# Weight blocks in pairs: one 2 MB transfer into one of 7 double slots, in a decoder block on eight cores

## What was changed

The blocks are grouped into units: two neighbours of `ORDER` each (k0 with k1, k2 with k3), gate5 with up5 at the place of gate5, and down5 alone. One transfer fills one double slot of 2 MB (1 MB for a pair of keys) and counts its semaphore once; `arrived` waits for the whole unit, and each block is still multiplied by itself. There are 7 double slots, and a slot is free when the unit's last block in TensorE's order has been multiplied. Down5 goes in its three pieces into the first half of a double slot.

```diff
-SLOTS = 15
+SLOTS = 7
+UNITS, _rest = [], list(ORDER)
+while _rest:
+    _name, _i = _rest[0]
+    if _name[0] == "k":
+        _pair = [(_name, 0), (f"k{int(_name[1]) + 1}", 0)]
+    elif _name == "gate5":
+        _pair = [("gate5", 0), ("up5", 0)]
+    elif _name == f"down{FFN_CHUNKS - 1}":
+        _pair = [(_name, 0)]
+    else:
+        _pair = _rest[0:2]
+    UNITS.append(_pair)
+    _rest = [block for block in _rest if block not in _pair]
 def ring():
-    slots, free = [], [(None, s) for s in range(SLOTS - 1)]
-    for b in range(N_BLKS):
-        free.sort(key=lambda f: -1 if f[0] is None else f[0])
-        before, slot = free.pop(0)
-        slots.append((slot, before))
-        free.append((b, slot))
-        if b == AT["v1", 1]:
-            free.append((b, SLOTS - 1))
+    slots, free = [], [(-1, s) for s in range(SLOTS)]
+    for unit in UNITS:
+        free.sort()
+        freed_by, slot = free.pop(0)
+        slots.append((slot, freed_by))
+        free.append((max(AT[block] for block in unit), slot))
     return slots
+PLACE = {block: (n, j) for n, unit in enumerate(UNITS) for j, block in enumerate(unit)}
-        raw = [sb(f"raw{s}", 8 * s, [P, BLK]) for s in range(SLOTS)]
+        raw = [sb(f"raw{s}", 16 * s, [P, 2, BLK]) for s in range(SLOTS)]
         def arrived(eng, name, i=0):
-            b = AT[name, i]
-            slot = RING[b][0]
-            eng.wait_ge(landed[slot], 16 * (1 + sum(RING[n][0] == slot for n in range(b))))
+            unit = PLACE[name, i][0]
+            slot = RING[unit][0]
+            eng.wait_ge(landed[slot], 16 * (1 + sum(RING[n][0] == slot for n in range(unit))))
...
-                    sp.dma_start(dst[:, :], wstream[STORED.index((name, i))]).then_inc(landed[slot], 16)
+                    first, second = (STORED.index(block) for block in unit)
+                    sp.dma_start(raw[slot][:, :, :], wstream[first:second + 1:second - first].rearrange("b p c -> p b c")
+                                 ).then_inc(landed[slot], 16)
```

More of the change, by code:

```diff
@@ L223, in block_of @@
         def block_of(name, i=0):
-            return raw[RING[AT[name, i]][0]]
+            unit, j = PLACE[name, i]
+            return raw[RING[unit][0]][:, j, :]
         def arrived(eng, name, i=0):
-            b = AT[name, i]
-            slot = RING[b][0]
-            eng.wait_ge(landed[slot], 16 * (1 + sum(RING[n][0] == slot for n in range(b))))
+            unit = PLACE[name, i][0]
+            slot = RING[unit][0]
+            eng.wait_ge(landed[slot], 16 * (1 + sum(RING[n][0] == slot for n in range(unit))))
         def used(eng, name, i=0):
@@ L253, in _, with load @@
         def _(sp):
[L254 to L264, removed]
-                else:
-                    sp.dma_start(dst[:, :], wstream[STORED.index((name, i))]).then_inc(landed[slot], 16)
+            def load(n):
+                unit = UNITS[n]
+                slot, freed_by = RING[n]
+                if freed_by >= 0:
+                    sp.wait_ge(block_used, freed_by + 1)
+                if unit[0][0][0] == "k":
+                    first = int(unit[0][0][1])
+                    sp.dma_start(raw[slot][:, :, 0:BLK // 2], kstream[first:first + 2].rearrange("b p c -> p b c")).then_inc(landed[slot], 16)
+                elif len(unit) == 1:
+                    for m, cs in enumerate((slice(0, 2 * HALF), slice(2 * HALF, 3 * HALF), slice(3 * HALF, 4 * HALF))):
+                        sp.dma_start(raw[slot][:, 0, cs], wstream[STORED.index(unit[0])][:, cs]).then_inc(last_landed[m], 16)
+                else:
+                    first, second = (STORED.index(block) for block in unit)
+                    sp.dma_start(raw[slot][:, :, :], wstream[first:second + 1:second - first].rearrange("b p c -> p b c")
+                                 ).then_inc(landed[slot], 16)
             for n in range(4):
                 sp.dma_start(xt[:, 2 * n:2 * n + 2, :], x_t[:, 2 * n:2 * n + 2, :]).then_inc(xt_landed[n], 16)
[L270 to L274, removed]
+            for n in range(len(UNITS)):
+                load(n)
+                if UNITS[n][0] == ("gb0", 0):
                     sp.wait_ge(ln_rows_zeroed, 1)
@@ L280, in _ @@
                                          ).then_inc((lnw_landed, lnb_landed)[n], 16)
-                if ORDER[b] == ("up1", 1):
+                if UNITS[n][1:] == [("up1", 1)]:
                     used(sp, "vg1", 1)
```

## The program it belongs to

```python
xn = rms_norm(h, norm1_w[l])
proj = xn @ w_in[l] + b_in[l]
u, v, q, k, vg, r, g_lr, gate_a, gate_b = jnp.split(proj, split_points, axis=-1)
ya = chunked_sgu(jax.nn.gelu(u), jax.nn.gelu(v), ...)
gk = jax.nn.log_sigmoid((g_lr @ w_gk2[l] + b_gk[l])) / GLA_GATE_NORMALIZER
yb = gla(q, k, vg, gk, r, gla_norm_w[l])
merged = jax.nn.sigmoid(gate_a) * (ya @ w_branch_a[l]) + jax.nn.sigmoid(gate_b) * (yb @ w_branch_b[l])
h = h + merged @ w_out[l]
xn2 = rms_norm(h, norm2_w[l])
h = h + (jax.nn.silu(xn2 @ w_ffn_gate[l]) * (xn2 @ w_ffn_up[l])) @ w_ffn_down[l]
return rms_norm(h, final_norm_w)
```

## The kernel as it stood

| | |
|---|---|
| time before, median of 2 runs | 255.82 us (255.13 to 256.51) |
| the profiled execution's own time | 256.67 us |
| its span, slowest core | 254.9 us (8 cores: 250.6 to 254.9) |
| TensorE (PE) busy | 217.1 us, 85% of the span |
| weight queue's transfers | 93.5% of the span of 16 DMA engines |
| chain of waits, by engine | PE 62%, DMA 29% |
| a weight block of 1024 KB, issue to landing | 25.7 us median, 70 of them |

### Its profile

The page is one execution under the profiler, slowest core; times in us unless marked ns, Lnnn a source line. Parts: engine busy times, 40 slices in busy tenths (PEclk is TensorE's granted clock), DMA queues, the critical chain, the costliest instruction groups (busy, mean ns, idle before and its releaser), DMA issues.

```text
span 254.9 us, 3419 instructions; the slowest of 8 cores (250.6 to 254.9 us)
## 1 busy us (share of the span) xinstructions
PE 217.1 (85%) x1502; PEld 133.9 (53%) x1502; DVE 49.8 (20%) x107; ACT 53.1 (21%) x87; POOL 13.9 (5%) x28
## 2 busy tenths in 40 slices
PE   0489999999999999999998968989999776647582
PEld 0474443446566446666885645656665355324251
DVE  0284330557403110601011022020100100000002
ACT  2079100764510335010110310013010010003002
POOL 8300070001000000000000000000000000000000
PEclk9999999999999999999999999999999999999999
DMA  7999999999999999999999999999999999999921
GB/s 134 252 312 341 320 346 333 336 345 309 325 354 330 314 343 339 334 342 337 334 325 338 345 327 333 344 335 324 348 334 341 330 343 338 329 334 334 302 95 41
DMA packets 12343, 79.78 MB, mean 313 GB/s; under 512 B 1503, under 2 KB 1787, under 8 KB 3368
## 3 DMA queue, kind: packets, MB, share of 16 engines
q1 hardware_dynamic: 11832, 78.79, 93.5%
q0 software_dynamic: 352, 0.63, 0.9%
q10 hardware_dynamic: 144, 0.13, 0.3%
HBM read 79.29 MB, written 0.26 MB: 312 GB/s over the span
## 4 chain that ended last, share of the span: by engine, by line
PE 62%; DMA 29%; DVE 3%; ACT 2%; issue 2%; DVEq 0%; ACTq 0%; POOLq 0%
PE acc L668 26%; DMA raw<-wstream 26%; PE acc L729 11%; PE acc L832 5%; PE acc L784 5%; DMA ident<-ident_d 3%; PE acc L857 3%; PE acc L771 1%; PE acc L707 1%; PE acc L752 1%; DVE xt L478 1%; PE acc L681 1%; PE acc L722 1%; PE acc L809 1%; PE acc L945 1%
## 5 line engine op out<-in xcount | busy, mean ns | idle before, releaser
L668 PE MATMUL acc<-raw,hw 128*64 128x256 f32 x320 | 35.9, 381 | 3.1 <-DMA raw<-wstream 3.1
L668 PE MATMUL acc<-raw,xn_own 128*64 128x256 f32 x288 | 33.9, 383 | 0.0
L668 PEld LDWEIGHTS acc<-raw,hw 128*64 128x64 f32 x320 | 22.4, 137 | 16.1 <-DMA raw<-wstream 5.4
L668 PE MATMUL acc<-raw,act_t 128*64 128x256 f32 x160 | 19.5, 385 | 10.7 <-DMA raw<-wstream 10.7
L729 PE MATMUL acc<-xt,raw 128*128 128x512 f32 x64 | 28.2, 595 | 0.0
L668 PEld LDWEIGHTS acc<-raw,xn_own 128*64 128x64 f32 x288 | 19.6, 137 | 11.4 <-issue 1.7
L668 PEld LDWEIGHTS acc<-raw,act_t 128*64 128x64 f32 x160 | 11.2, 136 | 18.7 <-DMA raw<-wstream 12.8
L729 PEld LDWEIGHTS acc<-xt,raw 128*128 128x128 f32 x64 | 12.0, 190 | 15.2 <-issue 14.3
L707 PE MATMUL acc<-ident,xt 128*128 128x128 f32 x32 | 6.5, 387 | 10.1 <-DMA ident<-ident_d 9.9
L784 PE MATMUL acc<-raw,xt 128*128 128x512 f32 x32 | 14.3, 594 | 0.0
L832 PE MATMUL acc<-sc_scaled,xr 128*128 128x256 f32 x64 | 14.1, 381 | 0.0
(11 more groups left out here) (201 smaller groups left out, 199.0 us busy)
## 6 DMA issues: line engine op xcount, KB each, us to landing
raw<-wstream SPq DMA_DIRECT2D x70, 1024.0 KB, 25.7
xt<-x_t SPq DMA_DIRECT2D x4, 512.0 KB, 8.6
raw<-kstream SPq DMA_DIRECT2D x4, 512.0 KB, 16.7
raw<-wstream SPq DMA_DIRECT2D x1, 512.0 KB, 32.0
raw<-wstream SPq DMA_DIRECT2D x2, 256.0 KB, 29.0
swt<-sgu_wt POOLq DMA_DIRECT2D x1, 256.0 KB, 12.3
mask_f<-score_mask POOLq DMA_DIRECT2D x1, 128.0 KB, 11.1
out<-y ACTq DMA_DIRECT2D x1, 128.0 KB, 2.5
```

Source lines behind the costliest of these rows:

```text
L668: mm = pe.matmul(dst[h * T:(h + 1) * T, :], lhs(k), w[:, k, h * DV:(h + 1) * DV], start=(first and k == 0), stop=(last and k == 3), skip_g ...
```

## Measured

The kernel now needs 0.81% more time.

| | before | after |
|---|---|---|
| time, median | 255.63 us (12 runs, 255.13 to 256.71) | 258.03 us (13 runs, 256.71 to 259.22) |
| ratio, 95% interval | | 1.0081 (1.0058 to 1.0103) |
| span of the profiled execution, slowest core | 254.9 us | 257.8 us |
| its own time | 256.67 us | 259.63 us |

The kernel became slower by 0.8%: 2.4 us between the medians, 2.1 us (1.5 to 2.6) by the ratio. This is "within 2%", inside the range of 254.5 to 261, and 0.5 us above the 257.5 that were predicted.

A forecast was written before the change was run, and what follows sets the result against it. The prediction took the kernel to be bound by its weight stream from about 200 us on. It summed 255.8 + 1.95 (down4's wait) - 0.3 (fewer completions) = 257.5 us, between 254.5 and 261.

The forecast's parts named there:

- the prediction's main term: At the tail, down4's first half waits for its second, leaving TensorE two blocks and down5 instead of one: plus 1.95 us.
- Fewer completions, minus 0.3 us: Over the whole stream, some 35 fewer transfer completions may win back part of the loss, estimated at 0.3 us.
- The rival, a queue run dry near 50 us: Engines drift over 3.3 us, the queue restarts late: 4 us lost, 261.8 us; chance 0.16 for slower by over 2%.
- tight but not dry: At the front, until the last key is multiplied at 54.8 us, 1.1 MB or 3.3 us of transfers are still queued.
- Up5 beside gate5: Gate5 waits 3 us longer for up5, at no cost: TensorE has that slack and up4 arrives with up5 there.

## Afterwards

### Why the prediction was right, and which of its terms were not

The main cause of the measured outcome is the wait of down4's first half for its second. Both now come in one 2 MB transfer, and when it lands, at the end of a stream that is no later than before (243.4 us both times in the mean of seven cores), TensorE has two blocks to multiply instead of one. That was the prediction's main term, and three runs show it. With down4 alone sent in two transfers again the changed kernel took 256.49 us, 1.0029 of the kernel before. With nothing but this wait added to the kernel before it took 258.57 us, 1.0118. With a wait for both blocks of every pair but gate5 with up5, and single slots and 1 MB transfers kept, it took 257.54 us, 1.0083, where the whole change measured 1.0081. That the sum came within 0.5 us is partly luck: this term was 0.2 us too large, the gain beside it did not come, and what TensorE's clock may cost was left out.

**The size of that term.** The prediction took 1.95 us, the duration of a block's row. At full clock a second block adds 1.72 us: two in one row take 3.67. Neighbouring blocks overlap in the rows, so starts are the better measure: in the kernel before, down5 began 1.78 us after down4's second half, whose row lasts 1.95.

**Fewer completions, minus 0.3 us.** This step failed: the prediction took 0.3 us off for fewer transfers, an estimate that rested on no row, and no run shows it. There were 37 transfers and 592 packets fewer, and the stream went no faster: 335 GB/s between 168 and 200 us on the slowest core after, 336 before. With down4 split again, 36 transfers fewer brought a ratio of 1.0029, not one below 1. The Trainium skill's page "DMA: Bandwidth & Descriptors", section Bandwidth, has a transfer of 1 MB at 341 GB/s and one of 16 MB at 425, both issued from GpSimd on a core whose neighbour is idle, and asks for at least 1 MiB. No gain from 1 MB to 2 MB shows here, where eight cores stream at once. A likely reason, not tested, is that with 24.5 us from issue to landing and 6 us of stream per transfer some four are in the queue, so that the start of one is hidden behind the bytes of another.

**Left out: TensorE's clock in the tail.** With pairs the waits ahead of the last blocks are longer (2.36 and 2.85 us on one core, where single blocks had waited 0.37 to 1.92), and the engine came out of some of them slower. On one core of the changed kernel the last two blocks, after 2.85 us of idling, took 5.12 us at a mean granted clock of 0.66; after 2.36 us they took 3.67 at 1.00. With the one wait at down4 in the kernel before, idle times of 3.0 to 4.5 us brought 5.1 to 6.1 us in seven of eight cores. The Trainium skill's page "TensorE: Matmul & The Clock Gate", Part 1, tells of a clock that is throttled by default and released by activity, and these rows agree: 1.00 ahead of the longer wait, 0.66 behind it. By the ratio the change cost 2.1 us (1.5 to 2.6), and the block alone makes 1.7 of them; the interval leaves up to 0.9 us for the clock and everything else. An attempt to hold the clock with spare matmuls ahead of the last pairs gave 258.79 us, 1.0110 (1.0069 to 1.0150), no better than the change, so what the clock costs in the usual run stays open.

**The rival, a queue run dry near 50 us.** The prediction called the front of the stream tight but not dry, and named a dry queue that costs 4 us as the strongest way to a slower kernel (its 261.8 us for that leaves out the gain of 0.3 us that its own sum counts). No such loss came about, but tight had a price that the prediction put at nothing. Between 54 and 70 us the cores moved 316 GB/s in the mean, where the kernel before had 335, though the DMA engines' busy share stayed at 9; on the slowest core it was 283, some 2.5 us of stream by these figures. It goes with the double slots: with down4 split again the changed kernel had 313 GB/s there and with spare matmuls 316, and the kernel before, with its single slots, had 334 with the one added wait and 336 with a wait for every pair. By the end the lag is not seen in the mean of the cores (the last pair at 243.4 us, as before), and the changed kernel with down4 split has the mean span of the kernel before, 252.0 us, in spite of it. Where it is made up, and whether it sets back the slowest core of some runs, is open.

**Up5 beside gate5.** That gate5 waits for up5 too was predicted to cost nothing. With this placement kept and down4 split, 0.3% is all that remains for it, the slots and the transfers together, and it lies in the spread of the cores and not in their mean.

### What to carry to other kernels

When a stream of weights sets the end and many transfers are already in flight, joining transfers does not make the bytes flow faster, but it makes the last consumer wait for more of them: the end moves by the work on everything that lands with the last byte. Join in the middle if slots or semaphores ask for it, and cut the last transfers small. Where larger slots leave the queue short for a while, read the rate and not only the busy share, which stayed at 9 here while the rate fell. To price such a tail, take the distance between the starts of neighbouring blocks, and ask whether the longer wait leaves the matrix engine's clock where it was.

### What the runs showed of the hardware that was not expected

The granted clock fell to its lower level in one wait for two blocks. The kernel before, with one added wait for both halves of down4, on core 5, in the timeline (x16 is one block):

```profile
234.46 1.95 PE L670 MATMUL acc<-raw,act_t 128*64 128x256 f32 x16 [0.82 <-DMA raw<-wstream]
240.71 6.03 PE L670 MATMUL acc<-raw,act_t 128*64 128x256 f32 x32 [4.30 <-DMA raw<-wstream]
246.56 1.91 PE L947 MATMUL acc<-raw,act_t 128*64 128x256 f32 x16
```

and the same core in stretches (us from:to, length, busy time of TensorE, its weight loads and three other engines, granted clock, DMA share, GB/s):

```profile
232.00:236.00 4.00, 3.18 (x30) 1.88 (x28) 0.00 (x0) 0.00 (x0) 0.00 (x0) 1.00 1.01 324
236.00:240.00 4.00, 0.41 (x4) 0.00 (x0) 0.00 (x0) 0.00 (x0) 0.00 (x0) 0.84 0.85 260
240.00:245.00 5.00, 4.29 (x20) 2.69 (x22) 0.00 (x0) 0.00 (x0) 0.00 (x0) 0.50 0.11 43
```

0.50 is 1.2 of 2.4 GHz. It had been 1.00 until the wait and fell within it (0.84 in the mean from 236 to 240 us), and the two blocks took 6.03 us, 2.4 us more than at 1.00. A wait isn't a sure sign of it: core 6 of the same execution idled 3.04 us there and took 3.67.

In the changed kernel's profiled execution cores 0 to 5 were granted 0.81 for most of the time after 160 to 175 us, between the two levels, while cores 6 and 7 had 1.00 from 168 to 200 us. The slowest core in two stretches (columns as above):

```profile
168.00:200.00 32.00, 31.20 (x234) 19.20 (x234) 2.43 (x6) 4.22 (x7) 0.00 (x0) 0.81 1.00 335
200.00:230.00 30.00, 29.79 (x244) 18.72 (x241) 2.06 (x3) 1.18 (x2) 0.00 (x0) 0.81 1.00 334
```

TensorE was busier for it (29.79 of 30 us from 200 us on, 18.96 in the kernel before, some of it work left over from before 200 us), and the stream lost next to nothing (334 GB/s, 337 before): while the weights set the pace, the slower clock only ate the waits. The Trainium skill's page "TensorE: Matmul & The Clock Gate", in Part 1, has a peak-current limit that takes a whole die to 13/16 of the clock. The size agrees (13/16 is 0.8125); here cores 4 and 5 showed it and cores 6 and 7 of the same die did not, so the trace differs in that.
